# Spreading the value products of prompt attention and moving the tile transposes of decode attention behind the scores

**Profiler page.** The page is one execution under the profiler, slowest core; times in us unless marked ns, Lnnn a source line. Parts: engine busy times, 40 slices in busy tenths (PEclk is TensorE's granted clock), DMA queues, the critical chain, the costliest instruction groups (busy, mean ns, idle before and its releaser), DMA issues. The chain is left out here.

```text
span 1703.2 us, 29489 instructions
## 1 busy us (share of the span) xinstructions
PE 1617.5 (95%) x10281; PEld 1433.5 (84%) x10281; DVE 945.1 (55%) x1847; ACT 568.4 (33%) x1241; POOL 232.0 (14%) x316
## 2 busy tenths in 40 slices
PE   6989999999997999999989999999999999999995
PEld 6978888888885566657859999999999999999985
DVE  4546666566664655543554644655446455564469
ACT  4435555555553333321223121211312213122131
POOL 1000000000000330002332120220211202112001
PEclk9989999999998999998998999999999999999998
DMA  5211110111104765533102120101102101011003
GB/s 158 68 51 30 26 24 12 27 26 23 18 1 128 224 219 173 169 104 99 38 16 87 63 63 25 62 27 46 62 25 62 61 25 62 12 62 49 1 25 112
DMA packets 149343, 109.17 MB, mean 64 GB/s; under 512 B 54792, under 2 KB 137926, under 8 KB 149113
## 3 DMA queue, kind: packets, MB, share of 16 engines
q1 hardware_dynamic: 146696, 101.76, 20.4%
q0 software_dynamic: 1968, 5.59, 1.2%
q10 hardware_dynamic: 576, 0.52, 0.1%
HBM read 101.88 MB, written 10.14 MB: 66 GB/s over the span
## 5 line engine op out<-in xcount | busy, mean ns | idle before, releaser
L1682 PE MATMUL banks<-act_hi,up_hi 128*128 128x352 f32 (+2 forms) x1056 | 340.4, 322 | 3.6 <-DVE up_lo L1920 3.6
L1683 PE MATMUL banks<-act_lo,up_hi 128*128 128x352 f32 (+2 forms) x1056 | 341.5, 323 | 0.0
L1684 PE MATMUL banks<-act_hi,up_lo 128*128 128x352 f32 (+2 forms) x1056 | 341.3, 323 | 0.0
L1682 PEld LDWEIGHTS banks<-act_hi,up_hi 128*128 128x128 f32 x1056 | 199.0, 188 | 3.7 <-ACT up_hi L1889 3.7
L1684 PEld LDWEIGHTS banks<-act_hi,up_lo 128*128 128x128 f32 x1056 | 199.0, 188 | 0.0
L1683 PEld LDWEIGHTS banks<-act_lo,up_hi 128*128 128x128 f32 x1056 | 198.8, 188 | 0.0
L1682 PE MATMUL banks<-gated_hi,down_hi 128*128 128x352 f32 (+2 forms) x528 | 172.0, 326 | 3.6 <-DVE o_t L2024 2.5
L1951 DVE TENSOR_TENSOR o_t<-o_t,banks 128x352 f32<-128x352 f32 x240 | 121.0, 520 | 95.2 <-PE banks L1684 95.0
L1930 DVE SCALAR_TENSOR_TENSOR conv_out<-conv_in,conv_now,conv_out 128x1072 f32<-128x1072 f32 x42 | 64.7, 1540 | 192.0 <-ACT conv_out L1830 192.0
L1683 PE MATMUL banks<-gated_lo,down_hi 128*128 128x352 f32 (+2 forms) x528 | 169.8, 322 | 0.0
L1684 PE MATMUL banks<-gated_hi,down_lo 128*128 128x352 f32 (+2 forms) x528 | 169.6, 321 | 0.0
(11 more groups left out here) (270 smaller groups left out, 3135.5 us busy)
## 6 DMA issues: line engine op xcount, KB each, us to landing
c_stage<-in_cache_kv_latent SPq DMA_DIRECT2D x252, 128.0 KB, 2.2
weight_stage<-in_w_f_up SPq DMA_DIRECT2D x44, 512.0 KB, 4.4
down_stage<-in_w_f_down SPq DMA_DIRECT2D x22, 512.0 KB, 4.2
o_t<-in_x_prompt SPq DMA_DIRECT2D x8, 512.0 KB, 3.8
rope_rows<-in_cache_k_rope SPq DMA_DIRECT2D x256, 16.0 KB, 1.9
r_stage<-rope_rows SPq DMA_DIRECT2D x16, 256.0 KB, 2.8
wo_stage<-in_w_a_out POOLq DMA_DIRECT2D x8, 512.0 KB, 4.4
x_again<-in_x_prompt SPq DMA_DIRECT2D x8, 512.0 KB, 3.5
```

What stands on the lines that cost most here:

```text
L1682: nc.tensor.matmul(o, ws[0], xs[0], start=first, stop=False)
L1683: nc.tensor.matmul(o, ws[0], xs[1], start=False, stop=False)
L1684: return nc.tensor.matmul(o, ws[1], xs[0], start=False, stop=last)
```

**Timings so far.**

| | before |
|---|---|
| median of 3 runs (lowest to highest) | 1702.24 us (1701.66 to 1705.04) |
| profiled execution, its own time | 1705.04 us |
| span of the profiled execution | 1703.2 us |
| mean granted TensorE clock | 0.978 |
| busy TensorE matmul / VectorE / ScalarE / GpSimd | 95% / 55% / 33% / 14% |

**Task.**

```python
def mla_attend_prompt(q_nope, q_rope, c_kv, k_r, w_a_uk, w_a_uv):      # 16 heads, Q_BLOCK = 128
    k_nope = jnp.einsum('bsc,chd->bshd', c_kv, w_a_uk)
    v = jnp.einsum('bsc,chd->bshd', c_kv, w_a_uv)
    ...
        sc = (jnp.einsum('bqhd,bkhd->bhqk', qn_b, k_nope)
              + jnp.einsum('bqhd,bkd->bhqk', qr_b, k_r)).astype(jnp.float32) * ATTN_SCALE
        sc = jnp.where(k_pos[None, :] <= q_pos[:, None], sc, -jnp.inf)
        p = jax.nn.softmax(sc, axis=-1).astype(v.dtype)
        return jnp.einsum('bhqk,bkhd->bqhd', p, v)
    ...

def mla_attend_sample(q_nope, q_rope, c_kv, k_r, cache_kv_latent, cache_k_rope, page_table, w_a_uk, w_a_uv):
    past_c = cache_kv_latent[page_table].reshape(b, -1, KV_LORA)       # 8 samples, 32 pages of 128 rows, 256 wide
    past_r = cache_k_rope[page_table].reshape(b, -1, QK_ROPE)
    q_lat = jnp.einsum('bqhd,chd->bqhc', q_nope, w_a_uk)
    sc_past = (jnp.einsum('bqhc,bkc->bhqk', q_lat, past_c)
               + jnp.einsum('bqhd,bkd->bhqk', q_rope, past_r)).astype(jnp.float32) * ATTN_SCALE
    ...
    p = jax.nn.softmax(jnp.concatenate([sc_past, sc_new], axis=-1), axis=-1).astype(c_kv.dtype)
    o_lat = (jnp.einsum('bhqk,bkc->bqhc', p[..., :n_past], past_c)
             + jnp.einsum('bhqk,bkc->bqhc', p[..., n_past:], c_kv))
    return jnp.einsum('bqhc,chd->bqhd', o_lat, w_a_uv)
```

**Patch.** In `attend` the value products of groups 3 and 2 run in four parts over four steps, where they ran in two parts over two; those of group 1 in three parts at steps 13 to 15, where they ran at once at step 14. In `decode` TensorE does `tiles(n + 2)` after `scores(n + 1)`, where it did them ahead of the probability transposes of item n. ScalarE copies the first unit of `tiles(n + 2)` ahead of `exp(n + 1)` and the others after it. VectorE copies its units after `row_max(n + 1)`, where it copied them ahead of `probs_t(n)`. The same instructions run as before, in another order.

```diff
--- before.py
+++ after.py
@@ -479,7 +479,8 @@
 INV_AT = {7: 3, 10: 2, 13: 1}
 BANK = {"q02": 1, "q12": 3, "q01": 1, "q11": 3, "k0": 1, "q00": 3}
 BEFORE = {"q01": "q02", "q11": "q12", "k0": "q01", "q00": "q11", "t1": "t0", "ql": "t1", "v0": "wt", "v1": "v0"}
-VALUES_AT = {5: (3, 0, 2), 7: (3, 2, 4), 9: (2, 0, 2), 11: (2, 2, 4), 14: (1, 0, 4)}
+VALUES_AT = {5: (3, 0, 1), 6: (3, 1, 2), 7: (3, 2, 3), 8: (3, 3, 4), 9: (2, 0, 1), 10: (2, 1, 2), 11: (2, 2, 3), 12: (2, 3, 4),
+             13: (1, 0, 2), 14: (1, 2, 3), 15: (1, 3, 4)}
 OUT_AT = {9: 3, 13: 2, 16: 1}
 
 
@@ -1145,11 +1146,11 @@
             tiles(1)
             for n in range(ITEMS):
                 q, step = item(n)
-                if n + 2 < ITEMS:
-                    tiles(n + 2)
                 transposes(n)
                 if n + 1 < ITEMS:
                     scores(n + 1)
+                if n + 2 < ITEMS:
+                    tiles(n + 2)
                 values(n)
                 if step == 0 and q:
                     latent_out(q - 1)
@@ -1185,9 +1186,11 @@
                 nc.scalar.activation(prob[:, i, 0:w], src, ACT.Exp, bias=neg[:, i:i + 1],
                                      accum_out=rs[:, i:i + 1]).then_inc(ex, 1)
 
-            def tiles(n):
+            def tiles(n, units):
                 f = filled(n)
-                for u in range(0, len(ct_units(f)) if item(n)[1] else 0, 2):
+                for u in units:
+                    if item(n)[1] == 0 or u >= len(ct_units(f)):
+                        continue
                     name, at = ct_units(f)[u], ct_before(f) + u
                     act.wait_ge(tr, at + 1)
                     if name == "rope":
@@ -1197,12 +1200,14 @@
 
             page_load(act, 0, 1)
             exp(0)
-            tiles(1)
+            tiles(1, (0, 2, 4))
             for n in range(ITEMS):
                 if n + 2 < ITEMS:
-                    tiles(n + 2)
+                    tiles(n + 2, (0,))
                 if n + 1 < ITEMS:
                     exp(n + 1)
+                if n + 2 < ITEMS:
+                    tiles(n + 2, (2, 4))
             act.wait_ge(uv, 1)
             copy(m.ot[0:V_HEAD, :, SEQ:TOK], ps[0:V_HEAD, 0, :].rearrange("p (h c) -> p h c", h=PAIRS)[:, :, 0:N_SAMPLE])
             copy(m.ot[V_HEAD:P, :, SEQ:TOK], ps[V_HEAD:P, 0, :].rearrange("p (h c) -> p h c", h=PAIRS)[:, :, N_SAMPLE:64])
@@ -1301,11 +1306,12 @@
             tiles(1)
             for n in range(ITEMS):
                 q, step = item(n)
-                if n + 2 < ITEMS:
-                    tiles(n + 2)
                 probs_t(n)
                 if n + 1 < ITEMS:
                     row_max(n + 1)
+                if n + 2 < ITEMS:
+                    tiles(n + 2)
+                if n + 1 < ITEMS:
                     denominators(n + 1)
                 update(n)
                 if step == STEPS - 1:
```

**Outcome.** Slower: a run takes 1.0% more time than it did.

| | before | after |
|---|---|---|
| median (lowest to highest) of 4 runs | 1701.95 us (1700.4 to 1705.04) | 1719.07 us (1718.37 to 1722.12) |
| profiled execution, its own time | 1705.04 us | 1715.69 us |
| span of the profiled execution | 1703.2 us | 1713.8 us |
| mean granted TensorE clock | 0.978 | 0.985 |

The ratio after to before is 1.0102, with a 95% interval of 1.0083 to 1.012: the change costs about 17 us. The range given was 1695.5 to 1703.0 us. The two profiled executions are only 10.65 us apart: that of before is the slowest of its four, that of after is faster than all four of its kernel.

What follows compares the result with a forecast made beforehand. TensorE was taken to bound both changed stages. Winning 2.3 us in the prompt part and 1.2 in decode, 3.5 in all, took 1702.24 to 1698.7 us, shaded to 1699.0 because moved waits often reappear; range 1695.5 to 1703.0.

Steps and rivals of the forecast that it cites:

- win only TensorE's idle time, or make new idle time: Both attention stages: TensorE bounds them and no instruction is added or removed, so only its idle time can change.
- the wait for the scaled queries: Prompt attention, next head pair's first score matmul: 6.2 us in 7 waits, of which 1.5 to 2 us would be covered.
- Page waits: Decode: some of the 5.4 us of waits for cached pages should go, as useful work stands ahead of tile transposes.
- A new wait at the start of decode: Decode start: about 1 us of new wait, as the first scores lose the second item's transposes as cover.
- ScalarE's tile copies behind the exponential come in time: Decode: values product (1.90 us) and probability transposes should suffice as cover before the next scores, in steady state.
- The wait for the copied probabilities in decode: Decode: the 1.3 us wait for d_probs_t should go, with the probability copy ahead of VectorE's tile copies.
- The smaller waits for probs_t in the prompt: Prompt attention: spreading the other values may take another 0.5 us of the 2.2 us of waits for probs_t copies.
- The way in which the time could end on the other side: Decode: some 30 items each wait 0.3 us for ScalarE's last copy, 9 us added, 1709 us; slower given 0.07.

**Why the prediction was wrong.**

The prediction was 1699.0 us, 3.2 us won; the measurement is 1719.07, 17 us lost.

**The step that failed** was the first: since the change adds no matmul and TensorE is nearly always busy, it could "win only TensorE's idle time, or make new idle time", and waits for other engines were all that was counted. The cost of matmuls by their order was put at nothing. But a matmul costs time by its neighbour too. Here a block of matmuls with 128x64 weights among those with 128x128 weights, or the other way round, costs about 0.3 us for going in and coming out, at a granted clock of 1.00, and the records put this down to no engine: it appears as weight loads whose idle time has no releaser ("issue"; for the prompt's value products 39 stops before, 86 after) and as longer steps from block to block. The main cause of the loss is that the change adds 48 such blocks to the prompt part (48 before, 96 after) and 24 to decode (36 before, 60 after).

- *Prompt.* With the new parts of the value products alone the kernel took 1714.22 us against 1702.97, 11.3 more. With the 4.2 us that the wait for scaled queries gave back, that is 15.5 us for 48 more blocks, 0.32 us each. The timeline gives as much. Blocks of 4, 8 and 12 full-width value matmuls held TensorE for 0.58, 1.01 and 1.44 us to the next start: 0.108 us for each matmul and 0.15 us that does not depend on their number. Ahead of the block the two transposes hold it for 0.33 us, and for 0.15 where 128x128 weights follow: 0.18 more. Together that is 0.33 us. With the value products as late but in their old five parts the kernel took 1696.29 us against 1702.43: it is the cutting that costs.
- *Decode.* With the new order alone it took 1711.19 us against 1702.97, 8.2 more. The four blocks of an item took 6.23 us where they took 5.93, and 24 x 0.30 is 7.2 us, by estimate. Waits add to it: TensorE's were 12.5 us in decode with the new order alone, 10.5 before. Of them 4.3 us are new, for VectorE's copy of the output of the pair before (o_latent), which the tile transposes had covered. With the whole change they were 10.7. That the seams cost, whatever the dependencies, is shown by a single transpose whose result nobody reads: among other transposes in each item it cost 4.0 us, between scores and values 10.8 us (in profiled decode alone 0.4 and 8.9 us over before). Transposes, scores and values of decode are all float32, so a change of type is not what costs.

The Trainium skill, TensorEngine Tiling (Array Packing), section Key Properties, says that changing the tiling mode, not just the tile, drains the TensorE. The traces agree with a price for the change of form, though what TensorE does at a seam is not in them: scores and values, both with 128x64 weights, follow each other in 1.77 us, and in 1.87 where 128x128 weights come next. They agree also in that a change of the kind of work, with weights of the same form, has no such price: the mask matmul and the transposes behind it, both with 128x128 weights, start 0.06 us apart, and where a value block stands behind the mask matmul, 0.15 us or more:

```profile
225.30 0.23 PE L658 MATMUL banks<-mask_r,ident_r 128*128 128x128 f32 x1
225.36 0.40 PE L669 MATMUL banks<-ident,probs 128*128 128x128 f32 x2
225.69 0.65 PE L687 MATMUL banks<-probs_t,v_rows 128*64 128x256 f32 x4
226.27 0.50 PE L581 MATMUL banks<-ck_hi,wk_hi 128*128 128x512 f32 x1
```

**What was right.** Putting the last value product behind the key projection covers the wait for the scaled queries: right, and larger than said; 6.2 us became 2.0, 4.2 us won where 1.5 to 2 us were forecast. The size was off by the same step: this last part holds TensorE for 0.37 us and makes the transpose ahead of it 0.17 us longer, which is nearly the 0.6 us by which each of the 7 waits fell; 0.2 to 0.3 us had been counted for its matmuls. Page waits fell, from 5.4 to 3.5 us; they were 3.2 to 3.7 in the three profiled kernels with the new copy orders of decode, and 5.4 to 8.3 in the five with the old. A new wait at the start of decode came, 0.5 us where about 1 was said. That ScalarE's tile copies behind the exponential come in time was right: 0.5 us of waits for them in the whole of decode.

**What was off besides.** The wait for the copied probabilities in decode, 1.3 us, was to go. It is not in the profile after, but neither is it in three profiled kernels that keep the old order; so its going is not shown to be the change's doing. The smaller waits for probs_t in the prompt were to fall by 0.5 us; they did not (2.2 us before, 2.3 after). The way in which the time could end on the other side was late tile copies, 9 us in decode. The size was nearly that of decode's loss, and that is luck, for the mechanism was not: tile copies were waited for once, 0.5 us.

**What stays open.** With the new decode order alone the loss is 8.2 us in time and 7.8 in profiled decode, and seams (7.2) and waits (2.0) make 9.2. With the whole change profiled decode lost only 3.0 us, where seams and waits make 7.4; the granted clock from 755 to 800 us was 0.96 there and 0.85 before, and what that is worth is not separated. The kernels with the two extra transposes differ by 5 to 7 us in time and by 8.5 in profiled decode. So the price of a seam in decode is known to a third or so from the times, and better from the timeline. No run had the decode order without its added seams and with its cover whole. The 2 us by which the value products in five late parts gained more than listed waits fell are unexplained.

**What to carry to other kernels.**

Before moving matmuls in a full TensorE, write down the weight form of each block in order, and count the changes between 128*64 and 128*128: here each added block cost about 0.3 us, which is more than most waits that such moves are meant to hide. Move blocks whole: the same products one step later in their five old parts were 6.1 us faster than before, in eleven parts 11.3 us slower. And for each block ask what wait it covers: with the tile transposes between probability transposes and scores, the waits for the exponential became 10.7 us, from 1.4, and those for o_latent 7.1, from none.

**What the runs showed of the hardware that was not expected.**

A busy share of TensorE can rise while it does less: 388.20 of 395 us busy with 2588 matmuls, against 381.94 with 2637. The time lost at a change of weight form is counted as busy, since records overlap: the median recorded value matmul takes 379 ns, its step in a block 108 ns, and the record of the transposes ahead (225.36 us, 0.40 long) ends behind the start of the value block (225.69). The Trainium skill, Perfetto Trace Analysis, section Tensor Engine Instruction (MATMUL, LD_WEIGHTS), says that the profiler estimates the end of a matmul from the size of the instruction; that fits, as minimum, median and maximum (272, 379, 431 ns) are the same in both kernels though the blocks take longer. Starts, not durations, are what to compare.
